# Four filler matmuls instead of one behind the second layer's routing ranks, in a two-layer decoder step

## The diff under test

`keep_busy(b, n)` multiplies the identity by 512 columns of constants into bank `b`, `n` times. The second layer calls it behind `rank_part(1)`, now with `n` of 4. Nothing else differs.

```diff
@@ def experts1() @@
             project(0, 6)
 
             rank_part(1)
-            keep_busy(0, 1)
+            keep_busy(0, 4)
 
             pe.wait_ge(sem("gates"), 2)
             list_pair(1, None)
```

## What the kernel has to compute

```python
def _hier_moe(hn, w_rg, b_rg, w_re, b_re, w_gate, w_up, w_down):
    t = hn.reshape(-1, D_MODEL)                      # 288 tokens
    pg = softmax(t @ w_rg + b_rg)                    # 4 groups
    pg_top, g_idx = lax.top_k(pg, 1)
    le_g = (t @ w_re + b_re)[the 8 experts of the chosen group]
    pe_top, e_idx = lax.top_k(softmax(le_g), 2)
    w = pg_top * pe_top / sum(pe_top)
    gates = one_hot(eid, 32) * w                     # 2 of 32 experts for a token
    a = silu(t @ w_gate[e]) * (t @ w_up[e]) * gates  # e = 0..31, hidden 256
    return sum over e of a @ w_down[e]
...
for i in range(2):
    h = h + mixer_i(rmsnorm(h))
    h = h + _hier_moe(rmsnorm(h), ...)
    h = h + sigmoid(rmsnorm(h) @ ple_w_gate[i]) * (p[i] @ ple_w_proj[i])
y = rmsnorm(h)
```

## Baseline

| | before |
|---|---|
| time, median of 3 | 1058.5 us (1055.85 to 1059.97) |
| the profiled execution's own time | 1059.58 us |
| its span | 1057.7 us |
| PE busy | 984.0 us (93%), 5289 matmuls |
| mean granted TensorE clock | 0.979 |
| chain that ended last, by engine | PE 67%, DMA 15%, issue 8%, DVE 3% |
| DMA | 299.94 MB, mean 284 GB/s |

### Its profile

How to read it: one execution, slowest core, us unless ns; L and a number is a source line. 1 busy time by engine, 2 the same in 40 slices (tenths; PEclk the granted TensorE clock), 3 DMA queues, 4 the chain that set the end, 5 groups by cost and what they waited for, 6 DMA issues and landing times.

```text
span 1057.7 us, 13591 instructions
## 1 busy us (share of the span) xinstructions
PE 984.0 (93%) x5289; PEld 606.7 (57%) x5289; DVE 363.9 (34%) x953; ACT 177.6 (17%) x370; POOL 85.8 (8%) x129
## 2 busy tenths in 40 slices
PE   6989899999989889999999999999999999977793
PEld 5767565655556446544477777777644444433372
DVE  4556224533322326412234444210532222201255
ACT  2123214111102112200121110001211111101121
POOL 2444000000000000000000000000111111110101
PEclk9999999999989999999999999999889999999997
DMA  9948797699999999532263233436579999999711
GB/s 360 371 151 269 311 421 282 277 419 420 421 420 421 420 421 402 202 158 82 87 271 108 92 120 120 145 120 239 193 317 420 418 417 418 419 419 422 283 46 45
DMA packets 56100, 299.94 MB, mean 284 GB/s; under 512 B 10178, under 2 KB 17666, under 8 KB 24034
## 3 DMA queue, kind: packets, MB, share of 16 engines
q1 hardware_dynamic: 44640, 276.87, 65.0%
q0 software_dynamic: 9376, 18.63, 5.3%
q10 hardware_dynamic: 2018, 3.53, 0.9%
HBM read 299.55 MB, written 11.51 MB: 294 GB/s over the span
## 4 chain that ended last, share of the span: by engine, by line
PE 67%; DMA 15%; issue 8%; DVE 3%; POOLq 3%; POOL 2%; ACT 1%; SPq 0%; DVEq 0%; ACTq 0%
PE ps L2224 9%; PE ps L2265 9%; PE ps L2194 8%; DMA ring_sb<-stream 7%; PE ps L2080 7%; PE ps L2089 4%; PE ps L1852 3%; PE ps L1780 3%; PE ps L1843 3%; PE ps L1764 3%; DMA scr_sb<-stream 3%; DMA hn_sb<-stream 2%; PE ps L1877 2%; POOLq L600 2%; PE ps L1885 2%
## 5 line engine op out<-in xcount | busy, mean ns | idle before, releaser
L2224 PE MATMUL ps<-hn_sb,ring_sb 128*128 128x288 f32 x384 | 97.9, 411 | 0.0
L2265 PE MATMUL ps<-scr_sb,ring_sb 128*128 128x288 f32 x384 | 95.2, 407 | 0.0
L2080 PE MATMUL ps<-ring_sb,scr_sb 128*64 128x512 f32 x312 | 80.6, 606 | 8.3 <-DMA ring_sb<-stream 7.7
L2194 PE MATMUL ps<-ring_sb,hn_sb 128*128 128x512 f32 x192 | 83.3, 593 | 0.0
L2265 PEld LDWEIGHTS ps<-scr_sb,ring_sb 128*128 128x128 f32 x384 | 72.2, 190 | 19.3
L2224 PEld LDWEIGHTS ps<-hn_sb,ring_sb 128*128 128x128 f32 x384 | 71.5, 190 | 19.3 <-issue 0.4
L1780 PE MATMUL ps<-scr_sb,ring_sb 128*128 128x288 f32 x256 | 64.8, 407 | 1.4 <-DVE scr_sb L933 1.4
L2194 PEld LDWEIGHTS ps<-ring_sb,hn_sb 128*128 128x128 f32 x192 | 36.3, 190 | 45.0 <-issue 44.8
L2080 PEld LDWEIGHTS ps<-ring_sb,scr_sb 128*64 128x64 f32 x312 | 25.8, 140 | 60.0 <-issue 59.9
L1780 PEld LDWEIGHTS ps<-scr_sb,ring_sb 128*128 128x128 f32 x256 | 48.4, 190 | 15.9 <-DVE scr_sb L933 2.8
L2080 PE MATMUL ps<-scr_sb 128*64 128x512 f32 x160 | 53.5, 594 | 3.0 <-DMA scr_sb<-stream 3.0
(11 more groups left out here) (333 smaller groups left out, 1296.4 us busy)
## 6 DMA issues: line engine op xcount, KB each, us to landing
ring_sb<-stream SPq DMA_DIRECT2D x194, 1024.0 KB, 19.2
scr_sb<-stream SPq DMA_DIRECT2D x46, 1024.0 KB, 21.1
ring_sb<-row_pages POOLq DMA_DIRECT2D x64, 128.0 KB, 5.1
hn_sb<-stream SPq DMA_DIRECT2D x8, 1024.0 KB, 23.8
scr_sb<-key_pages SPq DMA_DIRECT2D x24, 192.0 KB, 9.1
ring_sb<-key_pages SPq DMA_DIRECT2D x24, 192.0 KB, 5.9
scr_sb<-y_rows POOLq DMA_DIRECT2D x4, 512.0 KB, 5.9
scr_sb<-b_v SPq DMA_DIRECT2D x1, 1920.0 KB, 7.5
```

The source lines that it names most:

```text
L2080: last = mm(ps[64 * a:64 * a + 64, 2 + b, :], xT[:, k, 64 * a:64 * a + 64], slot(a + 2 * (k // 4))[:, (k % 4) * 512:(k % 4) * 512 + 512], ...
L2194: last = mm(v_bank(unit), hn_t[:, k, P * t:P * t + P], ring(s, k % 4 * 512, 512), start=(k == 0), stop=(k == KD - 1))
L2224: last = mm(bank((i + 1) % 4, T), ring(s, (i % 2) * D + k * P, P), hn_t[:, k, :], start=(k == 0), stop=(k == KD - 1))
L2265: last = mm(bank((m + 1) % 4, T), ring(s, (at % 16) * P, P), uT[:, k, :], start=(k == 0), stop=(k == FT - 1))
```

## A guess before measuring

The prediction took the chain of waits through VectorE's routing and then TensorE as the bound. Pairs 4.7 us earlier plus 1.9 us on the first products made 6.6, discounted to 5: 1053.5 us, range 1050.5 to 1058.5.

## Measured

Change in run time: -0.28%.

The changed kernel takes 1055.82 us (median of 20 runs, 1053.32 to 1061.54), the kernel before 1059.59 us beside it (20 runs, 1054.84 to 1061.16). The ratio is 0.9972 with a 95% interval of 0.9961 to 0.9983: 0.28% faster, about 3.0 us (the two medians lie 3.8 us apart; the text goes by the ratio). That is less than the 5 us that I forecast, while the time itself lies inside the forecast range.

A forecast was written before the change was run, and what follows sets the result against it.

The forecast's parts named there:

- Four fillers fill the idle time and end too late by 0.65 us: Before the first list: four fillers end at about 757.8 instead of 755.5, filling TensorE's 1.65 us idle, 0.65 too long.
- The clock stays up, and the pairs start 4.7 us earlier: Lists, projection and turning rows at full clock take about half; pairs start near 765.3 instead of 769.98, 4.7 us earlier.
- 1.4 forecast: Before the gather of the first rows lands, at about 763.3 us: a new TensorE idle of 1.4 us.
- The first products save 1.9 us: First pair's products at full clock: 6.87 instead of 8.76 us, 1.9 us more gained.
- The stream starts earlier, and the end moves with it: Behind the first pair: slots released earlier, saturated stream starts earlier, and the later 32.51 us wait for it shifts along.
- Of the full 6.6 us, 5 remain: Whole kernel: the full sum of 6.6 us gained, discounted to 5 because the clock may still fall later.
- The discount of 1.6 us for a late fall: Cut from 6.6 to 5 us: four-column lists and idle before the gather may bring a later fall, leaving 1 to 3.
- The way to the other side, the clock falls just the same and the fillers are a cost: Before the pairs: clock falls anyway, TensorE's lateness of 0.65 us or more reaches the end, 1059.3 us; slower given 0.10.
- That the idle time brings the fall: After the one filler: clock leaves 1.00 in TensorE's 1.65 us idle and is 0.50 at 768 to 770 us.

## Review

### Why the prediction was right in its mechanism and too large in its size

The main cause of the outcome: with one filler TensorE's clock is at 0.50 (1.2 GHz) for 10 to 17 us of this stretch (four traces), with four fillers for 0, 6.7 and 0 us (three traces). The stretch from the ranks to the end of the first pair's products takes 24.1 us in the mean with one filler ((25.87 + 22.88 + 22.78 + 24.83) / 4) and 20.8 us with four ((19.79 + 23.03 + 19.70) / 3). That is 3.2 us less. From the ranks to the end of the kernel it is 303.4 us with one filler (three traces; the fourth has another 10 us at 0.50 near the end) and 300.4 us with four, 3.0 us less, and the measured difference of the times is 3.0 us (0.28%). These are means of three or four single executions whose stretches overlap (22.78 to 25.87 us against 19.70 to 23.03), so that they meet to a tenth is luck.

- *Four fillers fill the idle time and end too late by 0.65 us.* Right. The first list began 757.14 - 752.80 = 4.34 us behind the ranks with one and 760.85 - 755.75 = 5.10 us with four, 0.76 us later, and the 1.65 us of idle time are gone.
- *The clock stays up, and the pairs start 4.7 us earlier.* Right in size where it holds: the first pair's products began 17.11 us behind the ranks before and 12.77 us after, 4.3 us less. The fillers and the first list were the chain, then the gather: it took 3.15 us from issue, and TensorE waited 1.08 us for it (1.4 forecast).
- *The first products save 1.9 us.* Right: 8.83 to 7.09 us, 1.7 less.
- *The stream starts earlier, and the end moves with it.* Right for most of it: the wait for the stream in the chain was 32.5 us before and 32.0 after, not longer. But where the clock held, the part of the kernel behind the stretch took 280.2 us in the mean (three traces, one of them with a fifth filler) against 278.8 where it fell (six traces, without one that has another 10 us at 0.50 near the end), so about 1.5 us were given back. The sum had put this at nothing; what makes it stays open.
- *Of the full 6.6 us, 5 remain.* Wrong, and this is the step that failed. I took the fall of one trace, 17 us at 0.50, as what the fall costs, and only discounted the case of a late fall with four fillers. Three more executions of the kernel before had 10.2, 10.2 and 13.7 us at 0.50 in the same place, and stretches 1 to 3 us shorter than the first. A held clock shortened the stretch by 24.09 - 19.75 = 4.3 us against the mean of the four, not by 6.6, and this is the mis-sized term, too large by half. The discount of 1.6 us for a late fall was about right: the late fall came in one of three traces with four fillers, at the wait for the gathered rows, and lost 3.3 us there, 1.1 in the mean.
- *The way to the other side, the clock falls just the same and the fillers are a cost.* It did not come. In no trace with four fillers of 512 columns did the clock fall before the rows were there, and the stretch was at most 23.03 us, though two of the four traces with one filler lay just below that (22.78 and 22.88 us). What comes near that rival is another kind of filler: with 19 four-column products in their place TensorE was busy without a pause and the clock went to 0.50 before the first list; the stretch took 31.0 us (one execution). So the full-width work of the fillers matters here, and not only that the idle time is gone. That the idle time brings the fall, as the prediction had it, is too simple in another way also: after the same idle time with one filler the clock left 1.00 within it in three traces, and 2.4 us behind it in the fourth.

With no filler at all the kernel took 1.0025 (1.0007 to 1.0044) times the kernel before, so one filler was already worth about 2.6 us, though the clock fell behind it in each of four traces. Why it was worth that, when the one trace without a filler had a stretch of only 22.94 us, stays open.

The gain is small beside the spread. In the three sets of times the ratio of the changed kernel was 0.9972 (0.9961 to 0.9983), 1.0001 (0.9979 to 1.0022) and 0.9962 (0.9941 to 0.9984). The second of these sets alone shows no gain, and its one trace is the one in which the clock fell. Medians over the executions of all three sets are 1058.92 us with one filler (82 executions) and 1056.32 us with four (43), 2.6 us apart. Executions of one kernel lie up to 12 us apart; the traces show the clock at 0.50 in other places too, as at 295 to 313 us, 380 to 395 us and after about 1040 us, for times that differ from one to the next.

The Trainium skill, page "TensorE: Matmul & The Clock Gate", section "Part 1: The HAM clock gate (the "warmup" mystery)", says that the monitor behind the clock runs on its own and is not started with the kernel, so that the same kernel changes its clock at different points from run to run. The traces agree that it differs: 17.0, 10.2, 10.2 and 13.7 us at 0.50 for the same instructions. Why it differs, no run here shows. The same page, in "HAM oscillation — how this bites in real kernels", puts falls down to gaps between matmuls. The run with four-column products had no gap (TensorE busy 2.00 of 2.00 us) and its clock fell to 0.50; there the measurement decides.

### What to carry to other kernels

A fall of TensorE's clock seen in one trace is one draw: before pricing it, look at the same stretch in several executions, since here it lasted 10 to 17 us for identical code. Here fillers paid that covered the whole wait with wide products, although they ended 0.76 us late; products of 4 columns in their place did not hold the clock. A second wait behind the fillers is where to look next: in one of three traces the clock fell there. A gain of 3 us under a spread of 12 us needs a stretch measured from a local anchor in the trace, and not only the time of the whole.

### What the runs showed that I had not expected

- TensorE at 100% busy with four-column products lost its full clock: 1.00 at 756 to 758 us, 0.96 at 758 to 760, 0.50 from 760 on, and the 38 products took 6.86 us.
- The clock came back at different points of the same work: in the first trace of the kernel before about 4 us into the first pair's products (8.83 us), in the second during the turn of its rows (1.65 us, products 7.09 us).
- Where the clock held in this stretch, the rest of the kernel took about 1.5 us longer (280.2 us against 278.8 in the mean). In two of the three traces the clock then fell for 3.4 us each at 929, 957 and 984 us, which the slices of the page, all at 9, hide. At the first of these places, behind a wait of 2.01 us for the stream, 16 products took 5.35 us; in the kernel before, behind a wait of 2.28 us, they took 3.65 us and the clock stayed at 1.00.
